# Hybrid decoder layer on one core: where the last list scatters, the first down weights and the overflow lists are issued

### What is the reference?

```python
h = layer_norm(DEEPNORM_ALPHA * x + mixed, ln1_g, ln1_b)
h2d = h.reshape(B * L, D)
eidx, ew = route(h2d, w_router, router_bias)          # 6 of 64 experts for each token
ffn = routed_experts(h2d, eidx, ew, w_exp_gate, w_exp_up, w_exp_down) + swiglu(h2d, w_sh_gate, w_sh_up, w_sh_down)
return layer_norm(DEEPNORM_ALPHA * h + ffn.reshape(B, L, D), ln2_g, ln2_b)
...
# routed_experts: the tokens of each expert are cut into blocks of 128
yb = lax.map(expert_block, (xb, blk_e)).reshape(P, D)  # swiglu(xblk, w_gate[e], w_up[e], w_down[e])
return jax.ops.segment_sum(yb * row_w[:, None], row_tok, num_segments=T)
```

### What does the change do?

Four things move. The scatters of the last three tiles (18) go from the end of `trunk` into GpSimd's first four steps of `experts`, six behind each of the first three gathers. The first four down weights and the two vectors of the last LayerNorm are loaded by SyncE at the start of `experts` and no longer in `trunk`. The overflow lists are loaded by GpSimd, not by SyncE, and only `4 * more` of them instead of 52: behind its first four steps GpSimd waits for all 54 scatters, reads each address, issues the loads, waits for them, and goes on with its gathers and scatters. VectorE takes them over after the blocks up to r = 3 instead of at the end.

```diff
--- before.py
+++ after.py
@@ -1603,7 +1603,7 @@
                 t_.matmul(A[0][:, 0:TC], w_hi[:, 1, k, :], oT_hi[:, k, 0:TC], start=k == 0, stop=k == 3)
 
 
-def trunk(nc, passed, begun, parts, mixT, ident, early, wo_parts, m_parts, wb, gu_in, ready, pages, wo1_in, w_d, d_in, ln2_in, a, h_rows, tok_list, meta):
+def trunk(nc, passed, begun, parts, mixT, ident, early, wo_parts, m_parts, wb, gu_in, ready, pages, wo1_in, w_d, d_in, a, h_rows, tok_list, meta):
 
     with ExitStack() as ctx:
         sb = lambda n, s, d=F32: ctx.enter_context(nc.sbuf_tensor("m_" + n, s, d))
@@ -1719,16 +1719,9 @@
                     sp.wait_ge(turned, 2 * t + 2)
                     sp.wait_ge(h_out_s[t % 3], 16 * (t // 3) + 16)
                     x_rows(t + 3)
-            sp.dma_start(g1, a["ln2_g"].partition_broadcast(P)).then_inc(ln2_in, 16)
-            sp.dma_start(b1, a["ln2_b"].partition_broadcast(P)).then_inc(ln2_in, 16)
             sp.wait_ge(bk, BK_STEPS)
             sp.dma_start(meta[0:P, :], meta_i[:]).then_inc(meta_out, 16)
             sp.dma_start(meta[P:P + 1, 0:1], nblk_i[0:1, :]).then_inc(meta_out, 16)
-
-            sp.wait_ge(up_done, 3)
-            sp.wait_ge(r_done, NT)
-            for s in range(4):
-                sp.dma_start(w_d[:, s].rearrange("p k n -> p (k n)"), a["w_exp_dn"][s]).then_inc(d_in[s], 16)
             sp.wait_ge(meta_out, 32)
 
         @block.gpsimd
@@ -1743,21 +1736,17 @@
                 n = n_of(t)
                 pool.wait_ge(var_ok, t + 1)
                 g.tensor_tensor(col[0:n, t, 1:2], col[0:n, t, 0:1], mhalf[0:n], ALU.pow).then_inc(rstd_ok, 1)
-            def listing(t):
+            for t in range(NT - G):
+                if t % G == 0:
+                    pool.wait_ge(slot_ok, t // G + 1)
                 for k in range(TOPK):
                     g.indirect_dma_start(tok_list, bass.IndirectOffsetOnAxis(ap=slot_c[:, t, k:k + 1], axis=0), entry[:, t, k, :], None).then_inc(listed, 16)
-            for t in range(NT - 2):
-                if t % G == 0:
-                    pool.wait_ge(slot_ok, t // G + 1)
-                listing(t)
             for s in range(3):
                 pool.wait_ge(h_out_s[s], 48)
             pool.wait_ge(l_done, NT // G)
             for s in range(3):
                 pool.wait_ge(g_ok, s + 1)
                 g.indirect_dma_start(xg[s][:], None, h_rows, bass.IndirectOffsetOnAxis(ap=g_idx[s][:, 0:1], axis=0), bounds_check=XT - 1, oob_is_err=False).then_inc(x_in_e[s], 16)
-            listing(NT - 2)
-            listing(NT - 1)
 
         @block.scalar
         def _(act):
@@ -2230,9 +2219,9 @@
         A = ctx.enter_context(nc.psum_tensor("e_A", [P, 512], F32))
         Y = [ctx.enter_context(nc.psum_tensor(f"e_Y{i}", [P, 512], F32)) for i in range(2)]
         y_out = [sem(f"y_out{c}") for c in range(2)]
-        (over_in, over_clear, s_ok, sig_ok, a1_ok,
+        (over_in, over_ok, over_clear, s_ok, sig_ok, a1_ok,
          act_ok, a_turned, aT_ok, d_done, y_act, y_dve) = [sem(n) for n in
-            "over_in over_clear s_ok sig_ok a1_ok "
+            "over_in over_ok over_clear s_ok sig_ok a1_ok "
             "act_ok a_turned aT_ok d_done y_act y_dve".split()]
         block = ctx.enter_context(nc.Block())
 
@@ -2264,28 +2253,22 @@
                 one = slice(e, e + 1) if isinstance(e, int) else bass.ds(e, 1)
                 sp.dma_start(w_d[:, s].rearrange("p k n -> p (k n)"), a["w_exp_dn"][one].rearrange("a p n -> p (a n)")).then_inc(d_in[s], 16)
 
+            for s in range(W):
+                down(s, s)
+            sp.dma_start(early[:, 0:D], a["ln2_g"].partition_broadcast(P)).then_inc(ln2_in, 16)
+            sp.dma_start(early[:, D:2 * D], a["ln2_b"].partition_broadcast(P)).then_inc(ln2_in, 16)
             more = quads(sp)
 
             def refill(r, s, e):
 
-                free = at(sp, r, W, s - W + 1)
+                free = sp.snap(r * W + (s - W + 1))
                 wait_alone(sp, gu_done, free)
                 gate_up(e, s)
                 wait_alone(sp, d_done, free)
                 down(e, s)
-            def overflow_list(b):
-                first = number(sp, b, 1, LIST - P)
-                sp.dma_start(over[:, bass.ds(b, 1), :].rearrange("p o two -> p (o two)"), tok_list[bass.ds(first, P), :]).then_inc(over_in, 16)
-            for s in range(W):
-                refill(1, s, W + s)
-            sp.wait_ge(listed, 16 * TOPK * NT)
-            sp.wait_ge(over_clear, 1)
-            with sp.Fori(2, OVER // W + 2) as r:
+            with sp.Fori(1, NE // W) as r:
                 for s in range(W):
                     refill(r, s, sp.snap(r * W + s))
-                    overflow_list(sp.snap(r * W + (s - 2 * W)))
-            for s in range(W):
-                refill(NE // W - 1, s, NE - W + s)
             with sp.Fori(NE // W, more + NE // W) as r:
                 for s in range(W):
                     refill(r, s, number(sp, sp.snap(r * W + (s - NE)), 0, NE - 1))
@@ -2323,6 +2306,19 @@
                 gather(s + 4, (s + 3) % W, 2 * s if s else None)
                 if s >= 2:
                     put_rows(s - 1, s % 2, s - 2)
+                if s < 3:
+                    t = NT - 3 + s
+                    for k in range(TOPK):
+                        g.indirect_dma_start(tok_list, bass.IndirectOffsetOnAxis(ap=slot_c[:, t, k:k + 1], axis=0), entry[:, t, k, :], None).then_inc(listed, 16)
+            pool.wait_ge(listed, 16 * TOPK * NT)
+            pool.wait_ge(over_clear, 1)
+            with pool.Fori(0, more) as r:
+                for s in range(W):
+                    first = number(pool, pool.snap(r * W + s), 1, LIST - P)
+                    pool.dma_start(over[:, bass.ds(pool.snap(r * W + s), 1), :].rearrange("p o two -> p (o two)"),
+                                   tok_list[bass.ds(first, P), :]).then_inc(over_in, 16)
+                wait_alone(pool, over_in, pool.snap(r * (16 * W) + 16 * W))
+            pool.sem_inc(over_ok, 1)
             with pool.Fori(1, more + (NE // W - 1)) as r:
                 for s in range(W):
                     gather(at(pool, r, W, s + 4), (s + 3) % W, at(pool, r, 2 * W, 2 * s))
@@ -2462,14 +2458,14 @@
                     kept(at(dve, r, W, s - 1), c)
                     if not (last and s == W - 1):
                         residue(at(dve, r, W, s), (s + 1) % W, 1 - c)
-            with dve.Fori(1, NE // W - 1) as r:
+            with dve.Fori(1, 4) as r:
                 four(r)
-            dve.wait_ge(over_in, 16 * OVER)
+            dve.wait_ge(over_ok, 1)
             v.tensor_copy(list_s[:, NE:], over[:, :, 0]).then_inc(lists_ok, 1)
             dve.wait_ge(lists_ok, 3)
             v.tensor_scalar(list_g[:, NE:], list_s[:, NE:], 3, None, ALU.logical_shift_right).then_inc(lists_ok, 1)
             dve.wait_ge(lists_ok, 4)
-            with dve.Fori(NE // W - 1, more + (NE // W - 1)) as r:
+            with dve.Fori(4, more + (NE // W - 1)) as r:
                 four(r)
             four(dve.snap(more + (NE // W - 1)), last=True)
             r = dve.snap(more + NE // W)
@@ -2792,7 +2788,7 @@
             GX = [ctx.enter_context(nc.psum_tensor(n, [P, 2, 512], F32)) for n in ("e_G", "e_T")]
             begun = (GX, pages[:, 0:2 * D].rearrange("p (c k n) -> p c k n", c=2, k=KD), x_turned, xT_act, xT_dve, gu_done, w_hi_ok, w_lo_ok)
             with nc.cleanup_on_exit():
-                trunk(nc, passed, begun, parts, mixT, ident, early, wo, m_parts, wb, gu_in, ready, pages, wo1_in, w_d, d_in, ln2_in, a, h_rows, tok_list, meta)
+                trunk(nc, passed, begun, parts, mixT, ident, early, wo, m_parts, wb, gu_in, ready, pages, wo1_in, w_d, d_in, a, h_rows, tok_list, meta)
             experts(nc, passed, begun, parts, acc_in, acc, yk_in, yk, shared, shared_done, ident, wb, gu_in, ready, w_d, d_in, early, ln2_in, a, h_rows, tok_list, meta, y_rows)
             finish(nc, GX, ident, acc_in, acc, yk_in, yk, y_rows, junk, w_tok, shared, shared_done, early, ln2_in, o["y_p"], o["y_s"])
```

### Where does the old version spend its time?

One profiled execution on the slowest core, in us unless ns is written; L12 is line 12 of the kernel. 1 busy time (PEld: TensorE's weight loads), 2 busy tenths in 40 slices (PEclk: granted clock), 3 DMA queues, 4 the chain that ended last, 5 costly groups with the idle time before them and its releaser, 6 DMA issues. The chain is left out here.

```text
span 1816.9 us, 27222 instructions
## 1 busy us (share of the span) xinstructions
PE 1744.3 (96%) x9506; PEld 1344.0 (74%) x9506; DVE 1074.8 (59%) x1711; ACT 694.8 (38%) x1110; POOL 318.6 (18%) x282
## 2 busy tenths in 40 slices
PE   8999999999999999999999699999999999999897
PEld 7999999999955555998877376767676767676532
DVE  3112442634346555745687467777777777777478
ACT  3112222312244454202110255656565656565322
POOL 0000321412010000000147422222212122221102
PEclk9999999999999999999999899999999999999998
DMA  6332533434223123625260699999999999998496
GB/s 213 95 93 82 164 115 114 140 123 135 74 66 94 34 72 133 227 81 174 80 249 4 196 373 361 405 387 399 387 414 395 369 393 375 393 408 342 159 423 255
DMA packets 138959, 408.60 MB, mean 225 GB/s; under 512 B 29108, under 2 KB 90708, under 8 KB 120276
## 3 DMA queue, kind: packets, MB, share of 16 engines
q1 hardware_dynamic: 114660, 337.99, 50.6%
q0 software_dynamic: 21344, 52.59, 7.5%
q10 hardware_dynamic: 2880, 17.04, 2.3%
HBM read 359.75 MB, written 67.80 MB: 235 GB/s over the span
## 5 line engine op out<-in xcount | busy, mean ns | idle before, releaser
L2505 PE MATMUL e_Y<-mixT,e_aT 128*128 128x512 f32 x544 | 245.1, 593 | 2.6 <-ACT e_aT L2347 1.6
L2514 PE MATMUL e_G<-w_lo,xT_hi 128*128 128x512 f32 x528 | 206.5, 391 | 0.0
L2428 DVE TENSOR_TENSOR w_lo<-wb,e_w_hi 128x1024 fp32r<-128x1024 f32 x132 | 152.9, 1220 | 41.8 <-ACT e_w_hi L2356 41.8
L2505 PEld LDWEIGHTS e_Y<-mixT,e_aT 128*128 128x128 f32 x544 | 98.0, 190 | 101.2 <-issue 100.8
L2428 DVE TENSOR_TENSOR w_lo<-wb,half_hi 128x1024 fp32r<-128x1024 f32 x128 | 148.2, 1220 | 41.3 <-ACT half_hi L2356 41.3
L1292 PE MATMUL banks<-x_hi,gw_hi 128*128 128x352 f32 x464 | 151.7, 327 | 1.5 <-DVE r_srg L1084 1.4
L181 PE MATMUL banks<-w_hi,x_hi 128*128 128x244 f32 x512 | 143.4, 280 | 8.8 <-DVE x_lo L235 8.8
L1292 PE MATMUL banks<-x_lo,gw_hi 128*128 128x352 f32 x464 | 148.8, 321 | 0.0
L1292 PE MATMUL banks<-x_hi,gw_lo 128*128 128x352 f32 x464 | 148.7, 321 | 0.0
L181 PE MATMUL banks<-w_hi,x_lo 128*128 128x244 f32 x512 | 142.5, 278 | 0.0
L181 PE MATMUL banks<-w_lo,x_hi 128*128 128x244 f32 x512 | 142.3, 278 | 0.0
(11 more groups left out here) (424 smaller groups left out, 3630.0 us busy)
## 6 DMA issues: line engine op xcount, KB each, us to landing
wb<-in_w_exp_gu SPq DMA_DIRECT2D x64, 2048.0 KB, 14.5
mixT<-in_w_exp_dn SPq DMA_DIRECT2D x68, 1024.0 KB, 13.3
yk<-d_y_rows SPq DMA_DIRECT2D x8, 3072.0 KB, 23.3
gw_sb<-in_w_gate SPq DMA_DIRECT2D x20, 512.0 KB, 6.6
d_proj<-o_sb SPq DMA_DIRECT2D x8, 1098.0 KB, 5.7
d_gateT<-r_g_out ACTq DMA_DIRECT2D x16, 528.0 KB, 2.6
pages<-in_cache_both SPq DMA_DIRECT2D x64, 128.0 KB, 2.0
wb<-in_w_exp_gu ACTq DMA_DIRECT2D x4, 2048.0 KB, 16.4
```

Of the source, the lines that this page charges most:

```text
L2428: v.tensor_tensor(w_lo[s][:, :, at_k, :], w_gu[s][:, :, at_k, :], w_hi[c][:, :, at_k, :].bitcast(F32), ALU.subtract).then_inc(w_lo_ok, 1)
L2505: mm = t_.matmul(Y[q][:], aT[:, c, k, :], w_d[:, s, k, q * 512:(q + 1) * 512], start=k == 0, stop=k == 1)
L2514: mm = t_.matmul(G[c], x[:, c, k, :], w[:, :, k, :], start=k == 0 and i == 0, stop=k == KD - 1 and i == 2)
```

### What were the times without the change?

| | |
|---|---|
| time, median of 3 runs | 1819.16 us |
| profiled execution: its time | 1819.16 us |
| profiled execution: its span | 1816.9 us |
| TensorE matmul busy | 1744.3 us (96%) |
| VectorE, ScalarE, GpSimd busy | 1074.8, 694.8, 318.6 us |
| DMA moved | 408.60 MB, 138959 packets, 29108 of them under 512 B |
| start of `experts` | 1030.4 us into the span |
| first routed matmul of `finish` | 1736.5 us into the span |

### What happened to the run time?

Run time went up by 0.60%.

The changed kernel takes 1829.99 us (median of 6 runs, 1822.11 to 1832.97) against 1818.17 us for the kernel before (median of 6, 1817.07 to 1821.88): ratio 1.0060, 95% interval 1.0038 to 1.0084, so slower by 0.6%. The profiled execution took 1829.32 us with a span of 1827.7 us. The single times of the changed kernel spread over 11 us, those of the kernel before over 5 here and over 10 in the 22 executions beside the experiments.

The account below looks back on a forecast made before the run. TensorE was taken to bound the expert loop at 10.0 us a block, and the barrier its start. Minus 13 us there plus a 20 us stall made about 7 us slower, 1826 us, range 1811 to 1838.

Parts of the forecast that it names:

- The gain at the barrier: At the expert stage's opening barrier: TensorE waits 2 to 3 us instead of 12.8, gaining about 10, plus 2.4 of clock.
- One stall, from GpSimd's wait and its reads: Early in experts: GpSimd's late gather arrives at about 78 us, wanted at about 57, so TensorE stalls some 20 us, once.
- The timetable of GpSimd: GpSimd early in experts: four steps to about 33 us, scatters landed 8 later, reads and issues 23, lists landed about 69.
- SyncE's 48 loads fewer give nothing, as TensorE never waits for weights: In the expert loop: fewer small loads on SyncE gain nothing, as TensorE never waits for weights there.

### Why was the prediction right, and where it was not?

The forecast was 1826 us, slower, in a range of 1811 to 1838: a gain of 13 us at the barrier against one stall of 20 us. It came out at 1829.99 us, ratio 1.0060 (1.0038 to 1.0084). Direction, range and the two opposed parts were right. Both were sized too small, the stall was put in the wrong place in part, and one term put at nothing was not nothing. That the sum still came near is partly luck. Against the forecast's 7 us the traces differ by 10.8: the stall that was forecast cost 9 us less, two that were not forecast cost 17.4, the barrier gave 3 more, and the loop and the end of the kernel together gave back 1.6.

- **The gain at the barrier**, forecast as 10 us of idle time and 2.4 us of clock. Measured: idle 12.8 to 1.2 us, and 9.6 to 7.1 us for the 16 matmuls at the granted clock of 1.0 (2.4 GHz) instead of 0.50 (1.2 GHz) for much of them, 14.1 us; with 2 us from an earlier end of the stage before it, whose cause was not isolated, 16.2. With the scatters moved alone TensorE also idled 1.2 us; with the weights alone 9.2. So it is the scatters on GpSimd that hold the barrier. With the weights out of the way it was 3.6 us shorter, in one trace each; the kernel took 5.6 us less. Why the weights share in it is not shown.
- **One stall, from GpSimd's wait and its reads**: this is the step that failed most. Three stalls cost 28.5 us, and 17.4 of them come earlier, from the row scatters: they landed 18.6 and 26.4 us behind their issue instead of about 10.6, and with two result buffers ScalarE waited for them. The forecast had row scatters land as usual and looked only at the next gather. With the scatters and the weights moved and the list loads left on SyncE both of these stalls stayed (6.2 to 7.5 us of idle each, 1824.15 us, ratio 1.0009); with the scatters held back by four blocks and memsets of about the same length on GpSimd in their place the row scatters freed their buffers in 13.5 and 13.7 us and the fifth down product came 11.4 us earlier. The list scatters stand ahead of the row scatters on GpSimd's DMA queue, beside weight loads that keep the DMA engines busy (a share of 0.95 to 1.07 in each 10 us from 1020 to 1080). In the kernel before the second and third row scatter met a share of 0.96 to 1.00 and held nothing up (the third landed in 12.0 us), so busy DMA engines alone don't do it. The Trainium skill, "DMA: Bandwidth & Descriptors", section "Queues, rings and completion order", says that each DMA engine takes turns between the queues that have work, a packet at a time; the late landings agree with that, but no run here shows the turns themselves.
- **The timetable of GpSimd**, forecast from the start of the stage: four steps to 33 us, scatters landed at 41, the four reads and issues 23 us more, next gather at 69. Measured from the stage's first matmul: the four steps to 35.8, the wait for the scatters over at 51.4, 15.8 us more to the last issue, the next gather at 70.2. Landing took 19.0 us instead of 8, a read with its issue 4.0 us instead of 5.8. The two errors nearly cancel, so the right time of the gather was luck. Because the earlier stalls had already put TensorE back, this part cost 11 us and not 20, and it was a row scatter and not the gather that ended it.
- **SyncE's 48 loads fewer give nothing, as TensorE never waits for weights**: this step failed too. It held for the 200 us that were looked at. Over the 59 blocks from the eighth to the 67th down product the kernel before took 595.0 us and the changed one 591.2, a gain of 3.8 us. Each kernel with the list loads on SyncE lost time there (before 3.8 us over 591.2, weights alone 1.5, scatters alone 8.0, both 5.0), and its ScalarE waited 19 to 47 times for gate and up weights; with the loads on GpSimd, with all moves or the lists alone, no block was late and ScalarE never waited for weights. SyncE's address read, 3.9 to 4.5 us, stands between a block's down load and the next gate and up load; that this makes the weights late is the likely reading, not a separate test.

The main cause of the measured outcome: GpSimd's wait and four address reads in the middle of its gathers and row scatters. Moved alone, the list loads made the kernel slower by a ratio of 1.0055 (1.0033 to 1.0077), 1831.80 us against 1821.32, with GpSimd away for 28 us and 10.3 us of idle TensorE. The other two moves together come to nothing, ratio 1.0009 (0.9998 to 1.0019), although each alone makes the kernel faster: the scatters 0.9960 (0.9938 to 0.9981), the weights 0.9969 (0.9956 to 0.9982). They draw on the same barrier, and together they bring in a second stall: the second row scatter frees its buffer only 26.0 us behind its issue. With the scatters alone ScalarE did not wait for it, and with both moves and the scatters held back TensorE did not stall there, so it takes both; that they do it by loading the DMA engines is likely, not shown. From the start of the stage's matmuls the seventh down product is at 78.9 us with the scatters alone and 86.7 with both.

What stays open: why the times of one kernel spread over 10 to 11 us (the kernel before too, in 22 executions), and how far the stalls differ between executions, as each kernel was traced once. The barrier is one example: TensorE idled 12.8 us there in the kernel before and 15.0 with the lists alone moved, though nothing ahead of it differs.

### What carries over to other kernels?

An engine that feeds the loop with gathers and empties it with scatters must not wait or read memory in between: with two result buffers a pause of 28 us made the kernel 10 us slower. An engine that seems to have slack is not free either: with the list loads on SyncE the loop lost 1.5 to 8.0 us over 59 blocks, spread so thin that a look at 200 us of the loop showed none. So look at the whole loop before a term is put at nothing. Work taken out of a barrier lands in the stage behind it, so add what it delays there, landing times of the same queue included, before the gain is counted. Two moves that each pay can cancel when both draw on one idle time and both load one resource; time each alone and then together.

### What did the runs show of the hardware?

- A `value_load` from memory took GpSimd 2.3 to 6.4 us (idle ahead of the second to fourth list load, two traces) while the DMA engines moved 300 to 370 GB/s; SyncE's took 3.9 and 4.5.
- 18 list scatters of small entries, issued in 30 us among weight loads, needed 19.0 us from the last issue to their landing. Behind them the first row scatter landed in 18.6 to 19.1 us instead of 10.6, and the second in 26.0 to 26.4 where the down weights were loaded in the same stretch too.
- Behind the barrier at the end of a stage GpSimd went on 9.8 and 12.0 us after its last scatter where 4 MB of weights were loaded in the same stretch, and 6.2 us after it where they were not; the DMA engines moved nothing in the last 4 of the 9.8 us. Where GpSimd had been free for 15 us, TensorE idled 1.2 us.
